# Down projection of a two-layer decoder: plain blocks of the hidden axis, or seven products of quarters

### What does this kernel compute?

```python
DEPTH = 2          # layers; D_MODEL 1024, D_FF 4096
# tokens: 1024 of the prompt and 32 decoded ones, together 1056 (TOK)
def _post_block(x, mix, g1, b1, w_up, w_down, g2, b2):
    x = _layernorm(ALPHA * x + mix, g1, b1)
    h = jax.nn.relu(jnp.einsum('nld,df->nlf', x, w_up))
    return _layernorm(ALPHA * x + jnp.einsum('nlf,fd->nld', h * h, w_down), g2, b2)
# each layer: x = _post_block(x, retention / HGRN2 / sliding-window mix(x), ...)
```

### Which lines change?

Tokens, hidden rows and output columns are each halved: the weights of one block of 256 hidden rows into its two 128-row halves and the two 512-column halves, the tokens of each side (512 and 544) into two halves. The four quarters of the output are computed from seven products of quarter sums and not from eight, with sums of weights (S1 to S4) and of hidden values (T1 to T4). The outermost loop is the product; each runs over the whole hidden axis in four steps (24 steps, and the seventh product in eight half steps) and is added up in PSUM, eight output pieces in six banks. A step has 96 matmuls of 256 or 272 columns, so a layer has 28 x 96 = 2688. GpSimd makes the weights' sums and the low parts of plain weights; VectorE makes the hidden values' sums, all their low parts and the low parts of the weights' sums. Each step reads its own quarter of the weights (1 MB) and of the hidden values (1.08 MB), three buffers deep; in products 2 and 6 a second quarter of each is read too. The seventh product runs one token side after the other, with the norms of token tiles that are ready between its half steps, in the order LAST_ORDER.

```diff
+DOWN_PRODUCTS = (Down((0, 0), None, (0, 0), None, 1), Down((1, 1), "S1", (0, 0), "T1", 1),
+                 Down((0, 0), "S2", (1, 1), "T2", 2), Down((1, 0), "S4", (1, 1), None, 1),
+                 Down((1, 1), None, (1, 0), "T4", 1), Down((0, 0), "S3", (1, 1), "T3", 2),
+                 Down((1, 0), None, (1, 0), None, 1))
+DCH = 4
+DCHUNKS = FBLOCKS // DCH
+LAST = len(DOWN_PRODUCTS) - 1
+DSTEPS = DCHUNKS * LAST
...
+        wd_at = ((16384, 24576), (0, 8192), (32768, 40960), (87168, 95360))
+        wd_hi = [place(f"wd_hi{j}", [P, DCH, 512], F32R, X0 + a)[0] for j, (a, _) in enumerate(wd_at)]
+        wd_lo = [place(f"wd_lo{j}", [P, DCH, 512], F32R, X0 + a)[0] for j, (_, a) in enumerate(wd_at)]
...
+        hid_at = ((78208, 69760), (112512, 104064), (95616, 87168))
...
+        s_keep, at = place("s_keep", [P, FBLOCKS, 512], F32, u0)
+        t_keep, at = place("t_keep", [P, FBLOCKS, WIDTH], F32, at)
...
+            def load_wd(l, n):
+                i, c = divmod(n, DCHUNKS)
+                if n == 0:
+                    sp.wait_ge(up_ready, product_done(l, FBLOCKS - 1, product_of("W12"), 1))
+                elif n == 1:
+                    sp.wait_ge(wq_lo_done, NPROD * SEVENS * (l + 1))
+                elif n == 2:
+                    sp.wait_ge(up_ready, UPS * (l + 1))
+                elif n < DSTEPS:
+                    sp.wait_ge(down_ready, step_done(l, n - 3))
+                else:
+                    sp.wait_ge(down_ready, step_done(l, (DSTEPS - 3, DSTEPS - 2, DSTEPS - 1, DSTEPS - 1)[c]))
+                j = wd_buffer(n)
+                sp.dma_start(wd_raw[j][:], down_weights(l, c, DOWN_PRODUCTS[i].weights)).then_inc(wd_in[j], 16)
...
+                for n in range(3, DSTEPS):
+                    load_wd(l, n)
+                    load_hid(l, n)
+                    if n in (3, 4):
+                        keep_weights(l, 1, n - 1)
+                        keep_hidden(l, 1, n - 1)
+                    if n == 8:
+                        sp.wait_ge(h_saved[1][0], saved(l, FBLOCKS - 1))
+                        sp.wait_ge(h_saved[1][1], saved(l, FBLOCKS - 1))
+                        load_x(l, 1, order[0])
+                        load_x(l, 1, order[1])
+                    if 17 <= n < 17 + DCHUNKS:
+                        keep_weights(l, 5, n - 17)
+                    if 18 <= n < 18 + DCHUNKS:
...
+            def down_group(l, g, e, weights, tokens, first, last):
+                d, s = 2 * (g % 2) + e, g // 2
+                w = SIDES[s][1]
+                out = ps[:, 2 * g - 2 + e, 0:w] if s else ps[:, g, e * w:e * w + w]
+                cols = slice(d * P, (d + 1) * P)
+                for k in range(DCH):
+                    hi, lo = tokens(k)
+                    done = three(out, weights[0][:, k, cols], weights[1][:, k, cols], hi, lo,
+                                 first and k == 0 and (s == 1 or e == 0), last and k == DCH - 1, s == 0)
+                return done
...
+            def down(l):
+                for n in range(DSTEPS):
+                    i, c = divmod(n, DCHUNKS)
+                    pe.wait_ge(wd_hi_done, wd_no(l, n))
+                    if DOWN_PRODUCTS[i].w_sum:
+                        pe.wait_ge(wd_sum_lo_done, wd_summed(l, n))
+                    else:
+                        pe.wait_ge(wd_lo_done, plain_low(l, n))
+                    pe.wait_ge(hid_hi_done, hid_no(l, n))
+                    pe.wait_ge(hid_lo_done, hid_no(l, n))
+                    j, w = wd_buffer(n), n % 3
+                    for g in range(4):
+                        if i and c == 0:
+                            pe.wait_ge(down_free, piece_free(l, i - 1, g))
+                        at, wide = (0, SIDES[0][1])[g // 2], SIDES[g // 2][1]
+                        for e in range(2):
+                            if n == 0:
+                                was = (("x40", "x40"), ("x41", "x41"), ("q210", "q211"), ("q120", "q121"))[g][e]
+                                pe.wait_ge(xd.sem, xd.at(was, seven_no(l, FBLOCKS - 1)))
+                            last = down_group(l, g, e, (wd_hi[j], wd_lo[j]),
+                                              lambda k: (hid_hi[w][:, k, at:at + wide], hid_lo[w][:, k, at:at + wide]),
+                                              c == 0, c == DCHUNKS - 1)
                         last.then_inc(down_ready, 1)
...
-            def down_last(l, part, d0, d1):
...
+            def down_last(l):
+                order = LAST_ORDER[l]
+                for m in range(HALVES_D):
+                    down_half(l, m, 0)
+                    if m == 0:
+                        back(l, 1, order[0])
...
+                    down_half(l, m, 1)
...
+                    if n == DCHUNKS + 1:
+                        for g in range(3):
+                            first_down(l, g)
+                    split_wd(l, n)
+                    if n == DCHUNKS + 1:
+                        first_down(l, 3)
+                    hid_high(l, n)
...
+            def down_sums(l, n):
+                i, c = divmod(n, DCHUNKS)
+                ks = slice(DCH * c, DCH * c + DCH)
+                kind, raw, keep = DOWN_PRODUCTS[i].h_sum, hid_raw[n % 3][:], t_keep[:, ks, :]
+                if kind:
+                    dve.wait_ge(hid_in[n % 3], hid_landed(l, n))
+                if kind == "T1":
+                    dve.wait_ge(t_keep_in[c], 16 * (2 * l + 1))
+                    v.tensor_tensor(keep, keep, raw, ALU.subtract).then_inc(hid_sum_done, 1)
+                elif kind == "T2":
+                    dve.wait_ge(hid_lo_done, hid_no(l, DCHUNKS * H_SUMS[0] + c))
+                    v.tensor_tensor(keep, raw, keep, ALU.subtract).then_inc(hid_sum_done, 1)
+                elif kind == "T4":
+                    dve.wait_ge(hid_sum_done, hid_summed(l, DCHUNKS * H_SUMS[1] + c))
+                    v.tensor_tensor(raw, raw, keep, ALU.subtract).then_inc(hid_sum_done, 1)
+                elif kind == "T3":
+                    dve.wait_ge(t_keep_in[c], 16 * (2 * l + 2))
+                    v.tensor_tensor(raw, raw, keep, ALU.subtract).then_inc(hid_sum_done, 1)
+            def hid_low(l, n):
+                (i, c), j = divmod(n, DCHUNKS), n % 3
+                src = t_keep[:, DCH * c:DCH * c + DCH, :] if DOWN_PRODUCTS[i].h_sum in ("T1", "T2") else hid_raw[j][:]
+                dve.wait_ge(hid_hi_done, hid_no(l, n))
+                v.tensor_tensor(hid_lo[j][:], src, hid_hi[j][:], ALU.subtract).then_inc(hid_lo_done, 1)
+            def sum_low(l, n):
+                (i, c), j = divmod(n, DCHUNKS), wd_buffer(n)
+                src = s_keep[:, DCH * c:DCH * c + DCH, :] if DOWN_PRODUCTS[i].w_sum in ("S1", "S2") else wd_raw[j][:]
+                dve.wait_ge(wd_hi_done, wd_no(l, n))
+                v.tensor_tensor(wd_lo[j][:], src, wd_hi[j][:], ALU.subtract).then_inc(wd_sum_lo_done, 1)
...
+            def collect(l, i, g):
+                if i < LAST:
+                    dve.wait_ge(down_ready, step_done(l, DCHUNKS * i + DCHUNKS - 1, g))
+                else:
+                    dve.wait_ge(down_ready, half_done(l, DCHUNKS * LAST_SIDES[l].index(g // 2) + DCHUNKS - 1, g % 2))
+                got = piece_of(g)
+                c11, c12, c21, c22 = (quarter_of(d, h, g) for d in range(2) for h in range(2))
+                if i == 1:
+                    v.tensor_tensor(c22, got, c11, ALU.add).then_inc(down_free, 1)
+                elif i == 2:
+                    v.tensor_tensor(c21, got, c11, ALU.add).then_inc(down_free, 1)
+                    v.tensor_tensor(c22, got, c22, ALU.add).then_inc(down_free, 1)
+                elif i == 3:
+                    v.tensor_tensor(c12, got, c22, ALU.add).then_inc(down_free, 1)
+                elif i == 4:
+                    v.tensor_tensor(c21, got, c21, ALU.add).then_inc(down_free, 1)
+                elif i == 5:
+                    v.tensor_tensor(c21, got, c21, ALU.add).then_inc(down_free, 1)
+                    v.tensor_tensor(c22, got, c22, ALU.add).then_inc(down_free, 1)
+                else:
+                    v.tensor_tensor(c11, got, c11, ALU.add).then_inc(down_free, 1)
             def feed(l):
...
+                hid_low(l, 1)
+                for n in range(2, DSTEPS):
+                    i, c = divmod(n, DCHUNKS)
+                    if i > 1 and c == 1:
+                        collect(l, i - 1, 0)
+                        collect(l, i - 1, 1)
+                    down_sums(l, n)
+                    if i > 1 and c == 1:
+                        collect(l, i - 1, 2)
+                        collect(l, i - 1, 3)
+                    hid_low(l, n)
+                    if DOWN_PRODUCTS[i].w_sum:
+                        sum_low(l, n)
+                order, (first, second) = LAST_ORDER[l], LAST_SIDES[l]
+                half_low(l, 0)
+                half_low(l, 1)
+                for g in range(4):
+                    collect(l, LAST - 1, g)
+                half_low(l, 2)
```

(248 more changed lines are left out.)

616 lines of the change are left out of this document (304 added, 312 removed).

### What does the profiler show before the change?

The page is one execution under the profiler, slowest core; times in us unless marked ns, Lnnn a source line. Parts: engine busy times, 40 slices in busy tenths (PEclk is TensorE's granted clock), DMA queues, the critical chain, the costliest instruction groups (busy, mean ns, idle before and its releaser), DMA issues. The chain is left out here.

```text
span 2687.4 us, 45171 instructions
## 1 busy us (share of the span) xinstructions
PE 2551.9 (95%) x18086; PEld 2363.7 (88%) x18086; DVE 1675.2 (62%) x3331; ACT 835.6 (31%) x1667; POOL 986.7 (37%) x1022
## 2 busy tenths in 40 slices
PE   8999988899999999999899999888999999999996
PEld 8998866798999999999899888667889999999996
DVE  3137778459755566666741487884596565666668
ACT  3245666133222221111132456561332222211110
POOL 0037667332455522222000475763325555212220
PEclk9999999699999999999999999996999999999998
DMA  5343232161333343223334432323613334433323
GB/s 193 132 156 107 73 109 78 42 198 71 96 96 120 121 160 95 90 94 108 99 133 140 159 107 71 98 78 72 190 40 107 118 96 145 135 92 96 96 77 114
DMA packets 225888, 295.83 MB, mean 110 GB/s; under 512 B 28816, under 2 KB 177616, under 8 KB 225648
## 3 DMA queue, kind: packets, MB, share of 16 engines
q1 hardware_dynamic: 225680, 292.94, 34.3%
HBM read 217.27 MB, written 77.66 MB: 110 GB/s over the span
## 5 line engine op out<-in xcount | busy, mean ns | idle before, releaser
L1105 PE MATMUL ps<-hid_hi,wd_hi 128*128 128x256 f32 (+2 forms) x800 | 257.1, 321 | 13.1 <-DVE acc_b L2839 7.1
L1105 PE MATMUL ps<-hid_hi,wdl_hi 128*128 128x256 f32 (+2 forms) x800 | 255.5, 319 | 0.0
L1106 PE MATMUL ps<-hid_lo,wdl_hi 128*128 128x256 f32 (+2 forms) x800 | 255.2, 319 | 0.0
L1106 PE MATMUL ps<-hid_lo,wd_hi 128*128 128x256 f32 (+2 forms) x800 | 255.0, 319 | 0.0
L1107 PE MATMUL ps<-hid_hi,wdl_lo 128*128 128x256 f32 (+2 forms) x800 | 254.9, 319 | 0.0
L1107 PE MATMUL ps<-hid_hi,wd_lo 128*128 128x256 f32 (+2 forms) x800 | 254.9, 319 | 0.0
L2823 DVE TENSOR_TENSOR acc_a<-ps,acc_a 128x512 f32<-128x512 f32 x208 | 143.9, 692 | 152.3 <-PE ps L1107 152.3
L3148 POOL TENSOR_TENSOR wq_lo_S<-ws,wq_hi_S 128x512 fp32r<-128x512 f32 x104 | 193.9, 1872 | 111.4 <-ACT wq_hi_S L2123 111.4
L2823 DVE TENSOR_TENSOR acc_b<-ps,acc_b 128x256 f32<-128x256 f32 (+1 forms) x416 | 178.3, 439 | 74.1 <-PE ps L1107 69.2
L3126 POOL TENSOR_TENSOR wl_lo<-wl_raw,wl_hi 128x2048 fp32r<-128x2048 f32 x14 | 66.1, 4724 | 402.9 <-ACT wl_hi L1818 402.9
L1106 PE MATMUL ps<-wi_lo,u_hi 128*128 128x320 f32 x600 | 186.2, 310 | 0.0
(11 more groups left out here) (329 smaller groups left out, 7848.5 us busy)
## 6 DMA issues: line engine op xcount, KB each, us to landing
wd_raw<-in_w_down SPq DMA_DIRECT2D x32, 1024.0 KB, 5.0
wq_raw<-in_w_up SPq DMA_DIRECT2D x26, 1024.0 KB, 6.1
wl_raw<-in_w_in SPq DMA_DIRECT2D x20, 1024.0 KB, 5.1
wi_raw<-in_w_in SPq DMA_DIRECT2D x15, 1280.0 KB, 6.5
hidscr<-h SPq DMA_DIRECT2D x32, 544.0 KB, 7.8
out_y<-xn SPq DMA_DIRECT2D x32, 512.0 KB, 5.1
hidscr<-h SPq DMA_DIRECT2D x32, 512.0 KB, 7.1
hid_raw<-hidscr SPq DMA_DIRECT2D x32, 512.0 KB, 3.5
```

The lines of the kernel that those rows point to most:

```text
L1105: nc.tensor.matmul(out, a_hi, b_hi, start=start, stop=False)
L1106: nc.tensor.matmul(out, a_hi, b_lo, start=False, stop=False)
```

### How fast was the old version?

| | before |
|---|---|
| median of 3 runs | 2691.52 us (2684.63 to 2691.63) |
| span of the profiled execution | 2687.4 us |
| TensorE matmuls (PE) | 2551.9 us busy (95%), 18086 matmuls |
| VectorE (DVE) | 1675.2 us (62%) |
| ScalarE (ACT) | 835.6 us (31%) |
| GpSimd (POOL) | 986.7 us (37%) |
| DMA | 295.83 MB, mean 110 GB/s |

### Faster or slower?

Faster: a run takes 1.4% less time than it did.

| | before | after |
|---|---|---|
| median | 2688.07 us (4 runs, 2682.56 to 2691.63) | 2650.58 us (4 runs, 2641.39 to 2653.48) |
| ratio after / before | | 0.9858, 95% interval 0.9835 to 0.988 |
| span of the profiled execution | 2687.4 us | 2648.9 us |

A forecast was written before the change was run, and what follows sets the result against it. TensorE was taken to bound the down projection. Of 83 us gained, 10 for starts, 7 for transfer waits and 13 for norms were given back and 4 added for the tail: 57 us, so 2635 us, 2615 to 2668 in 8 cases of 10.

The forecast's parts named there:

- Bound by TensorE, 41 us a layer from the count: Down projection: TensorE sets the pace; 368 us a layer falls to 327 us with 2688 matmuls, 83 us in all.
- The feeding engines keep up with a step of 11.7 us: Down projection steps: GpSimd has one 4.7 us operation, VectorE up to three of about 2.45 us, eight additions in some steps.
- Transfers as the cause of those waits: Where second quarters are read, demand of about 360 GB/s for four steps causes waits of 5 to 8 us in all.
- The chain of 18 us, from transfer to operands, in the 23 us that three buffers give: Down projection feeding: transfer, sum, high part and low part take about 18 us out of 23.
- Some 5 us of wait at the start of a layer: Down projection's first step waits for 2 MB, GpSimd's 4.7 us and the casts, some 5 us a layer.
- VectorE's norms in the last product, 13 us more than before over both layers, and a tail 4 us shorter: Last product: norms of seven tiles add some 8 us of waits, layer 0 some 5; two-tile tail saves 4 of 22.
- the 7 that stood for them: Term in the forecast's sum for waits where transfers double, put at 5 to 8 us in all.
- The strongest way to the other side: All 56 steps wait some 4 us for operands, 220 us, ending near 2830 us; slower had chance 0.06.

### Why was the prediction right in its direction, and where it was short?

The forecast was 2635 us (2615 to 2668); 2650.6 us was measured, against 2688.1 for the kernel before. The main cause of the speed-up is the smaller number of matmuls: with one product's matmuls done twice, so that the count is that of eight products, the kernel took 2740.5 us, 90 us more than with seven and 54 us more than the kernel before. The main reason why 37.5 us and not 85 came out is that VectorE and GpSimd block each other: with GpSimd's sums of the weights replaced by fills of the same length that read nothing, the kernel took 2612.3 us, 38 us less, 34.3 us of it in the 2 x 24 full steps.

- **Bound by TensorE, 41 us a layer from the count.** Right. Steps without a wait lasted 11.76 us, blocks before 23.25 us: 42.7 us a layer. (The 11.7 and 23.0 us of the prediction come from rows that count the matmuls over their edges too, so both were slightly short.)
- **The feeding engines keep up with a step of 11.7 us.** This step failed. I took each engine's time alone, GpSimd 4.7 us a step and VectorE three operations of about 2.4 us, both well under 11.7. They do not overlap: an operation of VectorE with two SBUF inputs took 6.23 us when GpSimd's sum was running and 2.36 us otherwise, so the times add up to 11.6 us of 11.76, with casts in between. The 24 full steps of the two layers lost 17.4 and 18.9 us, where I had put 5 to 8 us for waits in both together, and those for transfers. With the fills they lost 0.8 and 1.2 us.
- **Transfers as the cause of those waits.** Wrong. Demand did reach 0.90 to 1.01 of the queues' time, but with the extra quarters cut to a fourth of their size the steps lasted 299.8 and 298.2 us, against 299.6 and 301.1: no different in layer 0 and 3 us less in layer 1.
- **The chain of 18 us, from transfer to operands, in the 23 us that three buffers give.** The lead was long enough: with GpSimd's sums cut to 8 columns the steps took 282.9 and 283.5 us, the same as with fills of 4.7 us in the chain.
- **Some 5 us of wait at the start of a layer.** About right: 4.4 and 2.9 us, where it was 0.1 and 0.1.
- **VectorE's norms in the last product, 13 us more than before over both layers, and a tail 4 us shorter.** Neither came so. In layer 1 the seventh product took 60.9 us, 6.4 us over its steps (47.04) and seven transposes of tiles (7.4). The last two blocks of before, from the 14 blocks' end (worked out: 2277.7 + 14 x 23.25 = 2603.2) to 2665.0, took 61.8 us, with 54 us of matmuls and transposes in it by the same counting, so they waited about as long. In layer 0, where I had put 5 us more, the seventh product took 62.3 us (47.0 of them steps) and the last two blocks of before 70.8 us (46.5), so it had 9 us less and not more beside its products. The tail stayed as it was, 21.9 us against 22.4.
- **Not foreseen: 10 us in the next input projection.** In layer 0 five token tiles have their norm after the down projection, where three had. The second to eighth group took 139.7 us and not 129.6; TensorE waits for VectorE's low part and norm, and behind each of the two waits the granted clock is 0.50 (1341 to 1346 and 1357 to 1363 us). So much of what the seventh product of layer 0 gained seems only to have moved here. That is read from the trace and not tested by a run. The waits in both kernels (before, then after), each at the head of the matmul it ended on:

```profile
1367.75 1.38 PE L1101 MATMUL ps<-ident,xn 128*128 128x128 f32 x8 [2.91 <-DVE u_lo L2302]
```

```profile
1341.14 1.94 PE L1320 MATMUL ps<-ident,xn_f 128*128 128x128 f32 x8 [3.42 <-DVE u_lo L2589]
...
1359.20 1.06 PE L1320 MATMUL ps<-ident,xn_f 32*128 32x32 f32 x8 [5.62 <-DVE xn_f L2582]
```

Added up, the gain of the two profiled executions was 38.5 us and not 57. The full steps lost 29.3 us more than the 7 that stood for them. Against that, 14 us were misjudged the other way (2.4 in the count, 2.9 in the starts of the layers, 8.7 in norms, tail and next input projection together), and 3.2 us were lost outside these parts. That the time lies as near the forecast as it does is in part luck of that kind.

The strongest way to the other side, every step some 4 us longer as GpSimd and VectorE slow each other or transfers lag, named the right mechanism in its first half, but spread it over all 56 steps. It acts where the operations of both have two SBUF inputs and fill the step, mainly in products 2, 3 and 6, and costs 0.7 us a step on average (34.3 us in 48, what the fills gave back).

### What carries over to other kernels?

Work split between VectorE and GpSimd is not parallel when both read two inputs from SBUF: add their times, and if the sum comes near the length of a step, expect waits, however low each engine's own busy share is. Beside GpSimd fills, which only write, VectorE kept its full speed (2.28 us for 2048 columns). As 2048 columns held the pair 4.60 us on GpSimd and 2.28 us on VectorE here, such work is estimated to cost less in all on VectorE alone; that was not tried. A reduced matmul count should be priced together with that sum, step by step, and not by the shares of the page.

### What did the runs show of the hardware that was not expected?

An operation as small as one column is held as long as a large one. In the seventh product of layer 0 two steps of the Newton iteration, 128x1 and with both inputs in SBUF, normally about 0.16 us, took 4.5 us each, beside two low parts of GpSimd (9.33 us together); VectorE and GpSimd of the kernel after:

```profile
1256.39 9.33 POOL L3515 TENSOR_TENSOR wd_lo<-wd_raw,wd_hi 128x2048 fp32r<-128x2048 f32 x2 [7.49 <-ACT wd_hi L2332]
...
1256.68 4.53 DVE L2514 TENSOR_TENSOR newt<-rstd 128x1 f32<-128x1 f32 x1
...
1261.25 4.49 DVE L2516 SCALAR_TENSOR_TENSOR newt<-newt,var 128x1 f32<-128x1 f32 x1
1265.77 0.16 DVE L2519 SCALAR_TENSOR_TENSOR rstd<-newt,rstd 128x1 f32<-128x1 f32 x1
```

And a wait of TensorE of 2.9 us cost about 5.7 us: 51 matmuls against 98 in the 11.76 us around it, since the granted clock was 0.50 for 5.9 us behind the wait (0.71 over the whole stretch).
